# A hybrid decoder layer on one core: the gate additions of the third token tile move from the clear turns into the one-hot turns

## The chip, the cores and the metric

The kernel runs on one core of one Trainium2 chip. The metric is the device time of one execution in microseconds; a kernel's time is the median of several runs. The span is the time between the first and the last instruction that the profiler recorded in one execution; the execution itself lasts a little longer.

## The reference, cut to what matters

One decoder layer works on 512 tokens of 1024 numbers. Its first half (attention and RWKV mixing) plays no part here. Its second half retrieves, for each token and each of 8 heads, 16 of 16384 single-neuron experts, and adds them up:

```
q = (hf @ wq).reshape(T, PEER_HEADS, 2, PEER_HALF)
s = jnp.einsum('thcd,hcnd->thcn', q, subkeys)
sv, si = lax.top_k(s, PEER_TOPK)
cand = sv[:, :, 0, :, None] + sv[:, :, 1, None, :]
fv, fpos = lax.top_k(cand.reshape(T, PEER_HEADS, 256), PEER_TOPK)
gates = jax.nn.softmax(fv, axis=-1)
u = jnp.take(U, ic, axis=0)
act = jax.nn.gelu(jnp.einsum('chkd,cd->chk', u, xc), approximate=False)
vv = jnp.take(V, ic, axis=0)
y = jnp.einsum('chk,chkd->cd', gc * act, vv)
```

## The kernel before, in words

The 512 tokens are four tiles of 128. For the first three tiles every expert is computed densely: the activations of all 16384 experts, times a dense gate that is zero except for the picked experts, times V. For the fourth tile the 128 picks of each token (8 heads of 16) are fetched as rows of U and V.

**Turns of the expert scores.** `emit_experts` walks over 32 groups of four expert tiles. In each step of a group TensorE transposes the next U tile (`turn`, L1561), multiplies the present one by the tokens in 24 matmuls (`product`, L1581), and ScalarE and VectorE copy, split and evacuate. Turns 0 to 9 also route the tokens. Turns 10 to 25 (`SPREAD` to `CLEAR`) are the **one-hot turns**, `BLOCKS` = 16 of them: here the dense gates of tiles 1 and 2 are built, step by step, from one-hot matrices that VectorE makes (`hot_step`, L2233 and L2238) and TensorE multiplies (L2000, after its product). Turns 26 to 30 (`CLEAR` to `LAST`) are the **clear turns**, without one-hot work; the last group follows, and then the products with V (L2017 to L2019).

**Picked rows.** GpSimd fetches them (`fetch`, L1639): for one turn three U rows per token (four in a clear turn) into `wide`/`uraw`, then as many V rows into `vsel`. VectorE forms a `dot` with each U row (L1646) at steps 0 and 1 of the turn, and adds each weighted V row (`add`, L1665) at steps 2 and 3. A U buffer is fetched anew only after its dot, a V buffer only after its add. A dot that finds its rows missing holds up what stands behind it on VectorE: the one-hot matrices of the next step, for which TensorE waits at L1996.

**Additions.** The dense gates of tile 3 are not built from one-hots. GpSimd writes them by 128 indirect DMAs that add in HBM (`put_gates`, L1898, 128 numbers each, one for each head and rank). Two DMAs of one head never meet in an element, those of different heads can; so ahead of a head's first addition GpSimd waits until all 16 of the head before have landed (L1897):

```
for at in islice(picks_of, n):
    h, k = divmod(at, TOPK)
    if h and k == 0:
        pool.wait_ge(put[h - 1], 16 * TOPK)
```

GpSimd works through one written-out list: six additions in turn 9, then for each one-hot turn three U rows, three additions (the argument `between` of `fetched`), three V rows and four additions; then in the clear turns four U rows, four V rows and 4, 4, 2, 0 and 0 additions. SyncE loads the dense gates (`load_gates`) only after the additions of every head have landed and the activations of turn 30 have been stored. TensorE, VectorE and ScalarE have loops of their own and meet GpSimd at semaphores alone.

Of the kernel before, what the change touches and what calls it, by code (L numbers as in the profile page):

```python
# [24 lines left out]
BLOCKS = 16  # L25
# [1655 lines left out]
def emit_experts(nc, bank, banks, sem, v):  # L1681
# [10 lines left out]
    with ctx:  # L1692
# [176 lines left out]
        @block.gpsimd  # L1869
        def _(pool):  # L1870
            pool.iota(iota[:, :], pattern=[[1, P]], base=0, channel_multiplier=0,
                      allow_small_or_imprecise_dtypes=True).then_inc(iota_up, 1)
            pool.iota(token[:, :], pattern=[[0, 1]], base=0, channel_multiplier=1,
                      allow_small_or_imprecise_dtypes=True).then_inc(iota_up, 1)
            def query_rest(i, c):

                pool.wait_ge(wqh_up[c], START + i + 1)
                pool.wait_ge(q_up, START + 2 * i + (c - 1))
                pool.tensor_tensor(wql[c][:, :, :], wq[c][:, :, :], wqh[c][:, :, :].bitcast(F32), ALU.subtract)\
                    .then_inc(wql_up[c], 1)  # L1880
            for c in range(2):
                query_rest(0, c)
            with pool.Fori(0, ROUTED - 1) as i:
                for s in range(4):
                    scores.remainder(pool, i, s)
                    if s in (1, 2):
                        query_rest(i + 1, s - 1)
            grid = added.rearrange("i j (t o) -> (i j t) o", o=1)
            picks_of = iter(range(HEADS * TOPK))

            def put_gates(n):
# [6 lines that stand above are left out]
                    pool.indirect_dma_start(out=grid, out_offset=bass.IndirectOffsetOnAxis(  # L1898
                        ap=places[:, at:at + 1], axis=0), in_=FV[:, NT - 2, h, k:k + 1], in_offset=None,
                        compute_op=ALU.add).then_inc(put[h], 16)  # L1900
            with pool.Fori(ROUTED - 1, SPREAD - 1) as i:
                for s in range(4):
                    scores.remainder(pool, i, s)
            for s in range(4):
                scores.remainder(pool, SPREAD - 1, s)
                if s == 1:
                    pool.wait_ge(places_up, START + 1)
                    pool.wait_ge(gate_up, START + 1)
                put_gates(2 if s else 0)
            scores.remainder(pool, SPREAD, 0)  # L1910

            def fetched(first, c, done, back, between=0):

                for k in range(c):
                    if done + k >= back:
                        pool.wait_ge(sel.dot_up, START + done + k - back + 1)
                    sel.fetch(pool, sel.usel[first + k], sel.rows[0], done + k, sel.us_in[first + k])
                put_gates(between)
                for k in range(c):
                    if done + k >= back:  # L1920
                        pool.wait_ge(sel.y_up, START + 1 + done + k - back + 1)
                    sel.fetch(pool, sel.vsel[first + k], sel.rows[1], done + k, sel.vs_in[first + k])
            pool.wait_ge(picks_up, START + 1)
            for i in range(BLOCKS):
                fetched(0, 3, 3 * i, 3, 3)
                put_gates(4)
            pool.wait_ge(scores.ul_up, START + 4 * SPREAD + 1)
            for i in range(LAST - CLEAR):
                fetched(0, 4, LATER + 4 * i, 3 if i == 0 else 4)
                put_gates((4, 4, 2, 0, 0)[i])  # L1930
            assert next(picks_of, None) is None
            for g in range(1, LAST):
                fetched(2 * ((g - 1) % 2), 2, SECOND + 2 * (g - 1), 4)
# [438 lines left out]
```

## Time and profile before

| what | value |
|---|---|
| median of 3 runs | 1929.4 us (1927.38 to 1935.56) |
| the profiled execution | 1922.31 us |
| its span | 1920.6 us |
| TensorE matmuls busy | 1805.5 us, 94% of the span |
| VectorE busy | 1415.9 us, 74% |
| GpSimd busy | 784.9 us, 41% |
| ScalarE busy | 713.4 us, 37% |

The profiled execution is 7.1 us below the median of the runs. A busy time is the sum of an engine's instructions. GpSimd's time for a DMA is only the time in which it writes the transfer's descriptors; when the data has landed is read from what waited for it. The one-hot turns lie between about 855 and 1242 us of the span, the clear turns between 1242 and 1344 us.

### The profile page before, as it was taken

How to read it: one execution, taken by the hardware profiler on the slowest of the kernel's cores; microseconds unless marked ns; L12 is line 12 of the kernel's file. 1: busy time of each engine (PE TensorE's matmuls, PEld its weight loads, DVE VectorE, ACT ScalarE, POOL GpSimd, SP SyncE). 2: the span in 40 equal slices, each digit the busy share in tenths (PEclk: the TensorE clock that was granted, in tenths of full speed). 3: DMA queues.
4: the chain of work that ended last, by engine and by line, in shares of the span. 5: the costliest groups of instructions: out<-in, count | busy, mean ns of one | idle time of the engine just before them, and what ended most of it. 6: DMA issues, size and time to landing. Idle time of an engine off the chain costs nothing.

```text
span 1920.6 us, 32273 instructions
## 1 busy us (share of the span) xinstructions
PE 1805.5 (94%) x10195; PEld 1591.3 (83%) x10195; DVE 1415.9 (74%) x2906; ACT 713.4 (37%) x1284; POOL 784.9 (41%) x575
## 2 busy tenths in 40 slices
PE   3999899999879999999999999989899999999996
PEld 2677688886479999999999999989888888888885
DVE  6886556664838787858787877767588888888887
ACT  2342334441244545552333333322333333333331
POOL 5012522230043443478787877775133233333310
PEclk8999899999989999999999999999999999999998
DMA  8741600003523433359999999999799999999981
GB/s 309 258 147 33 175 1 1 1 1 137 214 85 113 136 109 131 116 159 264 277 305 302 304 294 287 304 325 361 279 409 381 351 356 356 355 355 354 354 294 72
DMA packets 284604, 435.15 MB, mean 227 GB/s; under 512 B 103970, under 2 KB 193412, under 8 KB 284548
## 3 DMA queue, kind: packets, MB, share of 16 engines
q1 hardware_dynamic: 229252, 300.12, 46.1%
q0 software_dynamic: 55296, 134.31, 21.1%
q8 instruction: 31, 0.51, 0.1%
q14 instruction: 25, 0.20, 0.0%
HBM read 379.77 MB, written 54.59 MB: 226 GB/s over the span
## 4 chain that ended last, share of the span: by engine, by line
PE 44%; POOL 4%; DMA 3%; issue 2%; DVE 2%; another core or an unknown queue 0%; ACT 0%; SPq 0%; DVEq 0%; ACTq 0%
PE bank L1581 13%; PE bank L2017 9%; PE bank L2019 9%; PE bank L2018 9%; POOL added L1898 3%; PE bank L1561 3%; PE bank L2000 2%; DMA wide<-in_peer_u,picks 1%; POOL wide L1639 1%; DMA added<-FV,last 1%; POOL vsel L1639 1%; DMA gadded<-added 1%; DMA vsel<-in_peer_v,picks 0%; DVE n_stats L1337 0%; DVE wide L2337 0%
## 5 line engine op out<-in xcount | busy, mean ns | idle before, releaser
L1581 PE MATMUL bank<-hh,uh 128*128 128x384 f32 x1024 | 355.8, 348 | 0.4 <-issue 0.4
L1581 PE MATMUL bank<-hl,uh 128*128 128x384 f32 x1024 | 344.1, 336 | 0.0
L2017 PE MATMUL bank<-vh,wh 128*128 128x512 f32 x768 | 298.8, 389 | 3.1 <-DVE wl L2296 3.1
L2019 PE MATMUL bank<-vh,wl 128*128 128x512 f32 x768 | 298.8, 389 | 0.0
L2018 PE MATMUL bank<-vl,wh 128*128 128x512 f32 x768 | 298.8, 389 | 0.0
L1639 POOL DMA_INDIRECT vsel<-in_peer_v,picks x128 | 143.8, 1123 | 260.3 <-DVE gt L1665 240.5
L2122 ACT ACTIVATE vh<-vraw 128x1024 fp32r<-128x1024 f32 x128 | 135.9, 1062 | 282.2 <-PE bank L2019 265.3
L1898 POOL DMA_INDIRECT added<-FV,last x128 | 213.4, 1667 | 60.7 <-issue 36.8
L2293 DVE TENSOR_TENSOR vl<-vraw,vh 128x1024 fp32r<-128x1024 f32 x128 | 156.5, 1223 | 72.1 <-ACT vh L2122 71.7
L1581 PE MATMUL bank<-hh,ul 128*128 128x384 f32 x1024 | 198.7, 335 | 0.5 <-POOL ul L1604 0.5
L1639 POOL DMA_INDIRECT wide<-in_peer_u,picks x108 | 138.5, 1283 | 144.7 <-DVE wide L1646 120.7
L1581 PEld LDWEIGHTS bank<-hh,uh 128*128 128x128 f32 x1024 | 193.9, 189 | 0.9 <-issue 0.9
L1581 PEld LDWEIGHTS bank<-hl,uh 128*128 128x128 f32 x1024 | 194.0, 189 | 0.0
L1581 PEld LDWEIGHTS bank<-hh,ul 128*128 128x128 f32 x1024 | 179.3, 188 | 0.8 <-POOL ul L1604 0.8
L1665 DVE SCALAR_TENSOR_TENSOR gt<-vsel,wsel,gt 128x1024 f32<-128x1024 f32 x128 | 164.2, 1283 | 12.6 <-DMA vsel<-in_peer_v,picks 5.2
L1612 DVE TENSOR_TENSOR ul<-bank,uh 128x512 fp32r<-128x512 f32 x174 | 112.4, 686 | 82.8 <-ACT uh L1589 55.4
L2017 PEld LDWEIGHTS bank<-vh,wh 128*128 128x128 f32 x768 | 144.1, 188 | 33.3 <-DVE vl L2293 3.5
L2019 PEld LDWEIGHTS bank<-vh,wl 128*128 128x128 f32 x768 | 144.1, 188 | 30.1
L2018 PEld LDWEIGHTS bank<-vl,wh 128*128 128x128 f32 x768 | 144.1, 188 | 29.8
L1561 PE MATMUL bank<-ident,urows 128*128 128x128 f32 x1024 | 136.6, 277 | 22.4 <-DVE ul L1612 12.3
L1604 POOL TENSOR_TENSOR ul<-uraw,uh 128x1024 fp32r<-128x1024 f32 x41 | 101.3, 2470 | 137.2 <-ACT uraw L1596 137.2
L1589 ACT ACTIVATE uh<-bank 128x512 fp32r<-128x512 f32 x256 | 145.6, 606 | 22.2 <-PE bank L1561 18.3
(342 smaller groups left out, 3147.6 us busy)
## 6 DMA issues: line engine op xcount, KB each, us to landing
urows<-in_peer_u SPq DMA_DIRECT2D x128, 512.0 KB, 6.3
vraw<-in_peer_v SPq DMA_DIRECT2D x128, 512.0 KB
scored<-act_out SPq DMA_DIRECT2D x128, 192.0 KB
act_in<-scored SPq DMA_DIRECT2D x128, 192.0 KB
gates<-SS SPq DMA_DIRECT2D x16, 1024.0 KB
gtile<-gates SPq DMA_DIRECT2D x32, 512.0 KB
wt<-in_w_in SPq DMA_DIRECT2D x19, 512.0 KB
wq<-in_peer_wq SPq DMA_DIRECT2D x18, 512.0 KB, 3.8
```

The costliest lines, as they stand in the source:

```text
L1561: last = pe.transpose(self.banks[2 + h][:, k * P:(k + 1) * P], self.u[s][:, (4 * h + k) * P:(4 * h + k + 1) * P], self.ident[:, :])
L1581: last = pe.matmul(bank, u[:, k, :], h[:, k, 0:TD], start=(n == 0), stop=(n == 3 * KD - 1))
L1589: act.activation(self.uh[s % 2][:, 4 * h:4 * h + 4, :], self.banks[2 + h][:, :].rearrange("p (k e) -> p k e", k=4), ACT.Copy)\
L1612: dve.tensor_tensor(self.ul[s % 2][:, 4 * h:4 * h + 4, :], self.banks[2 + h][:, :].rearrange("p (k e) -> p k e", k=4), self.uh[s % 2][:, 4 ...
L1639: pool.indirect_dma_start(out=into[:, :], out_offset=None, in_=row, in_offset=bass.IndirectOffsetOnAxis(ap=self.picks[:, at:at + 1], axis=0))\
L1665: dve.scalar_tensor_tensor(out=self.y[:, :], in0=self.vsel[k][:, :], scalar=self.wsel[:, k:k + 1], in1=self.y[:, :], op0=ALU.mult, op1=ALU ...
L1898: pool.indirect_dma_start(out=grid, out_offset=bass.IndirectOffsetOnAxis(ap=places[:, at:at + 1], axis=0), in_=FV[:, NT - 2, h, k:k + 1], ...
L2017: pe.matmul(b, wh[s][:, cols], vh[s][:, half], start=first, stop=False)
L2018: pe.matmul(b, wh[s][:, cols], vl[s][:, half], start=False, stop=False)
L2019: last = pe.matmul(b, wl[s][:, cols], vh[s][:, half], start=False, stop=stop)
L2122: act.activation(vh[s][:, :], vraw[s][:, :], ACT.Copy).then_inc(vh_up, 1)
L2293: dve.tensor_tensor(vl[s][:, :], vraw[s][:, :], vh[s][:, :].bitcast(F32), ALU.subtract)\
```

## The change

The 16 one-hot turns issue 122 instead of 112 additions: fourteen turns with 3 + 5, then one with 3 + 4 and one with 3 + 0. The clear turns issue none. The order of the additions among themselves stays, and so does every other instruction.

```diff
             for i in range(BLOCKS):
                 fetched(0, 3, 3 * i, 3, 3)
-                put_gates(4)
+                put_gates(5 if i < BLOCKS - 2 else 4 * (BLOCKS - 1 - i))
             pool.wait_ge(scores.ul_up, START + 4 * SPREAD + 1)
             for i in range(LAST - CLEAR):
                 fetched(0, 4, LATER + 4 * i, 3 if i == 0 else 4)
-                put_gates((4, 4, 2, 0, 0)[i])
```

Two places of GpSimd's list show it. `L1898` is an addition, `L1639` into `wide` a fetch of U rows and into `vsel` one of V rows; `put4_4` is the counter of the fifth head's landed additions (the other names are counters of dots and adds). First the wait of the sixth head for the fifth, before:

```order
L1639 DMA wide<-in_peer_u,picks 128x1024 [waits xt_up_1] x3
L1898 DMA added<-FV,last 2097152x1 x3
L1639 DMA vsel<-in_peer_v,picks 128x1024 [waits ada_summed_1] x3
L1898 DMA added<-FV,last 2097152x1
L1898 DMA added<-FV,last 2097152x1 [waits put4_4]
L1898 DMA added<-FV,last 2097152x1 x2
```

and in the changed kernel:

```order
L1639 DMA wide<-in_peer_u,picks 128x1024 [waits xt_up_1] x3
L1898 DMA added<-FV,last 2097152x1 x2
L1898 DMA added<-FV,last 2097152x1 [waits put4_4]
L1639 DMA vsel<-in_peer_v,picks 128x1024 [waits ada_summed_1] x3
L1898 DMA added<-FV,last 2097152x1 x5
```

The wait has moved from the second group of additions to the third addition of the first group. With eight additions in a turn all seven of these waits stand there, in every second turn from the second to the fourteenth; before, they stood at seven different places of a turn.

Then the end of the one-hot turns and the first clear turns, before:

```order
L1639 DMA vsel<-in_peer_v,picks 128x1024 [waits ada_summed_1] x3
L1898 DMA added<-FV,last 2097152x1 x4
L1639 DMA wide<-in_peer_u,picks 128x1024 [waits xt_up_1,ada_in21_1]
L1639 DMA wide<-in_peer_u,picks 128x1024 [waits xt_up_1] x2
L1639 DMA uraw<-in_peer_u,picks 128x1024 [waits xt_up_1]
L1639 DMA vsel<-in_peer_v,picks 128x1024 [waits ada_summed_1] x4
L1898 DMA added<-FV,last 2097152x1 x4
L1639 DMA wide<-in_peer_u,picks 128x1024 [waits xt_up_1] x3
```

and in the changed kernel:

```order
L1639 DMA vsel<-in_peer_v,picks 128x1024 [waits ada_summed_1] x3
L1639 DMA wide<-in_peer_u,picks 128x1024 [waits xt_up_1,ada_in21_1]
L1639 DMA wide<-in_peer_u,picks 128x1024 [waits xt_up_1] x2
L1639 DMA uraw<-in_peer_u,picks 128x1024 [waits xt_up_1]
L1639 DMA vsel<-in_peer_v,picks 128x1024 [waits ada_summed_1] x4
L1639 DMA wide<-in_peer_u,picks 128x1024 [waits xt_up_1] x3
```

The four additions at the end of the last one-hot turn and the four between the first and the second clear turn's fetches are gone.

## Rows read from the trace of the kernel before

**Rows 1.** Chain that ended last, one-hot stretch: start us, us, what.

```profile
956.15 1.01 POOL wide L1639
957.46 6.88 DMA wide<-in_peer_u,picks
...
967.68 1.15 PE bank L2000 x8
...
973.88 0.89 PE bank L2000 x8
...
1241.31 0.89 PE bank L2000 x8
1242.20 0.89 PE bank L1561 x8
```

**Rows 2.** Waits of TensorE, 850 to 1245 us: total us, times, longest.

```profile
PE bank L2000 <- DVE SS L2238: 4.8, 2, 2.5
```

**Rows 3.** Groups on GpSimd, 857.7 to 1238.2 us: count, busy us, mean ns, idle before.

```profile
L1898 POOL DMA_INDIRECT added<-FV,last x112 | 187.0, 1670 | 56.2 <-issue 32.3 <-DMA added<-FV,last 23.9
L1639 POOL DMA_INDIRECT vsel<-in_peer_v,picks x48 | 55.7, 1161 | 14.6 <-issue 14.6
L1639 POOL DMA_INDIRECT wide<-in_peer_u,picks x48 | 52.4, 1091 | 14.5 <-issue 14.5
```

**Rows 4.** GpSimd in order of time: first U fetch of three turns.

```profile
857.72 1.28 POOL L1639 DMA_INDIRECT wide<-in_peer_u,picks  x1 [0.16 <-issue]
...
1191.29 1.01 POOL L1639 DMA_INDIRECT wide<-in_peer_u,picks  x1 [0.30 <-issue]
...
1238.25 1.01 POOL L1639 DMA_INDIRECT wide<-in_peer_u,picks  x1 [0.30 <-issue]
```

**Rows 5.** Waits of GpSimd, 850 to 1245 us.

```profile
POOL added L1898 <- DMA added<-FV,last: 23.9, 6, 6.5
```

**Rows 6.** GpSimd in order of time: three heads' last addition, the next head's first.

```profile
889.32 1.55 POOL L1898 DMA_INDIRECT added<-FV,last  x1 [0.30 <-issue]
...
895.88 1.60 POOL L1898 DMA_INDIRECT added<-FV,last  x1 [1.10 <-DMA added<-FV,last]
...
943.60 1.56 POOL L1898 DMA_INDIRECT added<-FV,last  x1 [0.30 <-issue]
951.63 2.30 POOL L1898 DMA_INDIRECT added<-FV,last  x1 [6.47 <-DMA added<-FV,last]
...
1051.92 1.57 POOL L1898 DMA_INDIRECT added<-FV,last  x1 [0.30 <-issue]
1055.30 1.55 POOL L1898 DMA_INDIRECT added<-FV,last  x1 [1.81 <-DMA added<-FV,last]
```

**Rows 7.** Chain that ended last, first clear turn.

```profile
1259.52 1.60 POOL added L1898
...
1267.00 1.01 POOL wide L1639
...
1268.31 8.90 DMA wide<-in_peer_u,picks
```

**Rows 8.** TensorE in order of time, clear turns: transposes that open a step.

```profile
1267.77 1.25 PE L1561 MATMUL bank<-ident,urows 128*128 128x128 f32 x8
...
1279.13 1.97 PE L1561 MATMUL bank<-ident,urows 128*128 128x128 f32 x8 [5.93 <-DVE ul L1612]
...
1286.82 1.04 PE L1561 MATMUL bank<-ident,urows 128*128 128x128 f32 x8
...
1296.90 1.04 PE L1561 MATMUL bank<-ident,urows 128*128 128x128 f32 x8
...
1308.93 1.03 PE L1561 MATMUL bank<-ident,urows 128*128 128x128 f32 x8
```

**Rows 9.** Busy time by stretch: us, PE, PEld, DVE, ACT, POOL, granted clock, DMA, GB/s.

```profile
1280.00:1284.00 4.00, 4.00 (x16) 4.00 (x15) 3.87 (x8) 1.40 (x3) 3.45 (x2) 0.50 1.03 391
```

## The prediction

> **What bounds the kernel now.** TensorE is busy for 94% of the span, so the first view to read is the chain of work that ended last, and in it the places where it leaves TensorE. In the one-hot turns it does so once. Up to 957.46 us the chain runs on GpSimd, through fetches and additions one behind the other; then a U fetch lands, VectorE's late dots let the one-hot matrices go, and TensorE takes them at 967.68 [rows 1]. From there to 1242.20 the chain is TensorE alone: the 45 steps from 973.88 to 1241.31 take 5.94 us each, 23.77 a turn. The waits of TensorE say the same: two of 2.4 us on average in the whole stretch [rows 2]. So GpSimd sets the pace until the fifth one-hot turn and TensorE afterwards, and the question is how near GpSimd stays.
>
> The groups on GpSimd answer that. With 0.30 us between instructions an addition takes 1.670 + 0.30 = 1.97 us, a V fetch 1.46, a U fetch 1.39 [rows 3]. A turn of seven additions and six fetches is 7 x 1.97 + 3 x 1.46 + 3 x 1.39 = 22.35 us, 1.4 less than TensorE's turn. But GpSimd also stood still for 23.9 us, six times, until a head's additions had landed [rows 5]; less the ordinary 0.30 that is 22.1. Sixteen turns of 22.35 and 22.1 us make 379.7; from its first U fetch at 857.72 to the first of the clear turns at 1238.25 it took 380.5 [rows 4]. TensorE's sixteen turns are 380.3. The two engines are in balance, so any work put on GpSimd here shows.
>
> In the clear turns the chain leaves TensorE again: four additions from 1259.52 on stand ahead of the next turn's U fetches at 1267.00, the fetch issued at 1268.31 lands 8.9 us later [rows 7], and TensorE stands still for 5.93 us [rows 8].
>
> **The change, part by part.** No instruction is added or removed; ten additions move to an earlier place in GpSimd's list. No other queue is moved past.
>
> 1. *One more addition in fourteen turns.* 22.35 + 1.97 = 24.32 us a turn, before any wait. That is above TensorE's 23.77, so the cover that hid GpSimd's work is gone and GpSimd leads throughout.
>
> 2. *The seven waits for landed additions.* All now stand behind the second addition after the U fetches, with nothing between a head's last addition and the wait. The rows price such a wait from both sides. From the start of a head's last addition to the next head's first it took 3.38 us at the best place (1051.92 to 1055.30) and 8.03 at the worst (943.60 to 951.63) [rows 6]. Without a wait it would be 1.87, so the wait is worth 1.5 to 6.2. The mean of the six: 22.1 us idle, and at 889.32 three V fetches stood between and hid another 3.9 (6.56 less 1.87 is 4.7, of which only 1.10 less 0.30 shows as idle); 26.0 over six is 4.3. I take **4.3**. The place nearest to the new ones is the one at 889.32, where GpSimd leads as it will then, and its 4.7 is close to this; the short wait at 1051.92 falls where TensorE leads.
>
> 3. *The end of the one-hot turns.* The last of the seven waits falls in the fourteenth turn. The fifteenth turn's first U fetch then starts at 857.72 + 14 x 24.32 + 7 x 4.3 = 1228.3 us, against 1191.29 [rows 4]. Where GpSimd leads, TensorE takes the second step's one-hots 967.68 - 956.15 = 11.5 us after a turn's first U fetch [rows 1], so at 1239.8. The fifteenth turn issues seven additions and the sixteenth three, so from here TensorE is the slower one: six steps of 5.94 and the 0.89 of the last one-hots lead to the clear turns at 1276.4, against 1242.20: **34.2 us later**. TensorE's pauses of some 4 us in every second turn also cost clock. After the clear turns' 5.93 us pause it was granted 0.50, that is 1.2 of 2.4 GHz [rows 9], and the step from 1279.13 to 1286.82 took 7.69 us where 5.04 is normal [rows 8]. Inside the stretch this is paid while TensorE would wait for GpSimd anyway; after its last pause it counts, between 0 and 2.65. I take half, **1.3**.
>
> 4. *The clear turns without additions.* The U fetches of the second clear turn come four additions (7.5 us) earlier, more than the 5.93 us pause they caused. The step from 1267.77 to 1279.13 took 11.36 us instead of 5.04, the slow step after it 7.69, and the two from 1296.90 to 1308.93 together 12.03 instead of 10.08 [rows 8]: 6.3 + 2.65 + 1.95 = **10.9 us back**. The last 1.95 I count as a consequence of the first pause; without it 9.0 come back. GpSimd enters the clear turns with its fetches further ahead than before (three additions in the sixteenth turn instead of seven), so its late one-hot turns do not follow it there. What is late next is the load of the dense gates behind turn 30; it was not waiting for additions, so it moves with TensorE and costs what it cost.
>
> 5. *V fetches.* In the turns with a wait they come 4.3 us later, and the first add may wait for them. VectorE and TensorE then stand still a little earlier, and the next turn's dots, which GpSimd also issues 4.3 later, find that time already spent. I cost this at nothing; if it were not covered, it would lie within the upper bound of the wait.
>
> **The sum.** +34.2 + 1.3 - 10.9 = +24.6 us. The profiled execution took 1922.3 us, which gives 1946.9; the median of the runs shown is 7.1 above it, so the forecast is **1954 us**, 1.3% slower. With the wait at 1.5, no loss of clock and all of 10.9 back the sum is 34.2 - 19.6 - 10.9 = +3.7 (1933); with 6.2, 2.65 and 9.0 it is 34.2 + 13.3 + 2.65 - 9.0 = +41 (1971).
>
> **The rivals.**
>
> *Quick landings: not slower.* The place is the wait at L1897. If a head's last addition landed right behind its issue, little would be lost: at 2.2 us a wait the sum is +9.9, and below 0.8 it turns negative. For it: at 1051.92 the wait was worth only 1.5, and with longer turns the transfers are spread thinner. Against it: the two other places cost 4.7 and 6.2, and the addition is issued right behind three U fetches, of which one needed 6.88 us to land in the stretch where GpSimd led [rows 1]. At 1.5 it gives 1933 us. The Trainium skill's page "DMA: Bandwidth & Descriptors", section "Anatomy of one DMA — SWDGE (gpsimd) path", has a rule of this kind: a fixed cost of about 2.0 us plus the bytes. By it an addition of 512 bytes would land 2.0 us after its issue, an estimate from that page's figure, the wait would be worth 0.1 and the kernel would take 1923 us. The trace does not bear it out at the places where GpSimd waited: even the best stands at 3.38 [rows 6].
>
> *TensorE keeps the lead: faster.* If GpSimd's lateness were absorbed by fetches issued ahead, only the 10.9 us of the clear turns would show: 1918 us. Against it stands that the U buffers are single, one set a turn, and that TensorE already waited twice with seven additions a turn [rows 2].
>
> *The clear turns give nothing back.* If the pause near 1273 came from busy transfers (the DMA engines' share is 1.03 at 1280 us [rows 9]) and not from the additions, it would stay: +35.5, 1965 us. Against it: the additions stand in the chain directly ahead of the late fetches [rows 7].
>
> That the change would not do what it says is excluded by GpSimd's list, which shows the additions and the waits in their new places.
>
> **How the numbers follow.** The forecast (waits of 2.2 us and more, clear turns give back) gets 0.74, quick landings 0.13, TensorE's lead 0.03, no gain in the clear turns 0.10. A measurement of this kernel can tell about 0.5%, 9.6 us, from no change. Slower by more: 0.74 + 0.10, and a little of the quick landings, 0.85. Within it: the rest of the quick landings, 0.12. Faster: 0.03. The range reaches from the shortest wait (1933, with the median's own spread 1935) to the longest (1971): 1935 to 1970 leaves out less than 2 in 10.
>
> **What would show it.** In the changed kernel GpSimd's first U fetches of a turn should stand alternately some 24.3 and 28.6 us apart; six or seven waits for landed additions, 30 us in all beyond the ordinary gaps, should appear; TensorE should wait for one-hots in about every second turn, and the one-hot turns should end near 1276 us. The clear turns' steps should then be 5.04 us without the pause. The forecast is wrong if the waits at L1898 add up to under 15 us, if TensorE runs the one-hot turns at 23.8 us, or if a pause of some 6 us stays in the clear turns.

## The result and the profile after

The changed kernel took **1957.8 us** (median of 4 runs, 1953.16 to 1958.85); the kernel before, now with a fourth run, took 1928.4. The ratio is 1.0136, with a 95% interval from 1.0105 to 1.0167: slower by 1.4%, where 1954 and 1.3% were forecast. The profiled execution took 1956.95 us, its span is 1955.2, 34.6 longer than before. Lines below the edit have numbers smaller by one in the changed kernel: the one-hot matmuls are L1999 (L2000 before), VectorE's one-hots L2232 and L2237; L1898, L1639, L1561 and L1581 are as they were.

GpSimd's waits between 850 and 1290 us, against [rows 5]:

```profile
POOL added L1898 <- DMA added<-FV,last: 42.1, 7, 6.4
```

Seven waits for landed additions instead of six, and 42.1 us instead of 23.9. Two of the seven places, as GpSimd in order of time shows them (start, duration, line, operation, idle time ahead of it), against [rows 6]:

```profile
886.50 1.57 POOL L1898 DMA_INDIRECT added<-FV,last  x1 [0.30 <-issue]
894.49 1.83 POOL L1898 DMA_INDIRECT added<-FV,last  x1 [6.42 <-DMA added<-FV,last]
...
1099.72 1.04 POOL L1639 DMA_INDIRECT wide<-in_peer_u,picks  x1 [0.31 <-issue]
1101.07 1.60 POOL L1898 DMA_INDIRECT added<-FV,last  x1 [0.30 <-issue]
1102.97 1.60 POOL L1898 DMA_INDIRECT added<-FV,last  x1 [0.30 <-issue]
1110.87 1.55 POOL L1898 DMA_INDIRECT added<-FV,last  x1 [6.29 <-DMA added<-FV,last]
```

From the start of a head's last addition to the next head's first it takes 7.99 and 7.90 us here, 6.73 at the shortest of the seven places and 8.42 at the longest; their mean is 7.67. The shape is the same at each: three U fetches, the head's last two additions, then nothing to do.

The groups on GpSimd over fourteen one-hot turns, 854.6 to 1233.6 us, against [rows 3]:

```profile
L1898 POOL DMA_INDIRECT added<-FV,last x112 | 190.8, 1704 | 74.1 <-DMA added<-FV,last 42.1 <-issue 32.0
L1639 POOL DMA_INDIRECT vsel<-in_peer_v,picks x42 | 45.5, 1083 | 12.8 <-issue 12.8
L1639 POOL DMA_INDIRECT wide<-in_peer_u,picks x42 | 43.0, 1025 | 12.7 <-issue 12.7
```

Work and gaps without the waits: 190.8 + 45.5 + 43.0 + 32.0 + 12.8 + 12.7 = 336.8, with the ordinary gap of 0.30 at the seven waits 338.9, which is 24.2 us a turn (forecast 24.32). That is 0.4 more than TensorE needs for a turn, and the waits come on top.

The first U fetch of the one-hot turns, of their fifteenth turn and of the clear turns, against [rows 4]:

```profile
854.62 1.28 POOL L1639 DMA_INDIRECT wide<-in_peer_u,picks  x1 [0.16 <-issue]
...
1233.69 1.08 POOL L1639 DMA_INDIRECT wide<-in_peer_u,picks  x1 [0.30 <-issue]
...
1270.16 1.79 POOL L1639 DMA_INDIRECT wide<-in_peer_u,picks  x1 [0.30 <-issue]
```

Fourteen turns took 379.07 us, against 333.57 before (857.72 to 1191.29). TensorE's waits between 850 and 1290 us, against [rows 2]:

```profile
PE bank L1999 <- DVE SS L2237: 26.0, 12, 7.2
PE bank L1999 <- issue: 9.5, 2, 6.1
```

TensorE now stands still ahead of its one-hot matmuls 14 times for 35.5 us, where it waited twice for 4.8. Twelve of these pauses end with VectorE's one-hots; for the other two the profile names no releaser. The chain that ended last shows the same hand over, late in the one-hot turns (start, duration, what), against [rows 1]:

```profile
1231.56 1.82 POOL added L1898
...
1233.69 1.08 POOL wide L1639
...
1235.08 7.51 DMA wide<-in_peer_u,picks
...
1245.61 1.49 PE bank L1999 x8
...
1253.43 0.89 PE bank L1999 x8
...
1283.13 0.89 PE bank L1999 x8
1284.03 0.87 PE bank L1561 x8
```

Up to 1235 us the chain is GpSimd's list, one addition behind the other; before, it left GpSimd at 957.46 for the rest of the one-hot turns. TensorE leads only from 1245.61 on. The clear turns follow at 1284.0, 41.8 us later than the 1242.20 of [rows 1].

TensorE in the clear turns, transposes that open a step, against [rows 8]:

```profile
1283.86 1.04 PE L1561 MATMUL bank<-ident,urows 128*128 128x128 f32 x8
1288.91 1.03 PE L1561 MATMUL bank<-ident,urows 128*128 128x128 f32 x8
...
1309.14 1.04 PE L1561 MATMUL bank<-ident,urows 128*128 128x128 f32 x8
...
1314.54 1.25 PE L1561 MATMUL bank<-ident,urows 128*128 128x128 f32 x8 [0.17 <-issue]
...
1321.90 1.25 PE L1561 MATMUL bank<-ident,urows 128*128 128x128 f32 x8 [1.22 <-DVE ul L1612]
...
1402.89 1.62 PE L1561 MATMUL bank<-ident,urows 128*128 128x128 f32 x8 [4.85 <-DVE ul L1612]
```

The pause of 5.93 us is gone, and a step takes 5.05. Two steps, at 1309.14 and 1314.54, still take 5.40 and 7.36 instead, 2.7 us over the normal. In the second of them ScalarE, which copies the next U tile for TensorE, stands still for 7.43 us, where some 3.5 are usual. The kernel before has a wait of the same kind between its steps at 1296.90 and 1308.93. First the line before, then the line in the changed kernel:

```profile
1300.82 0.49 ACT L1620 ACTIVATE act_out<-bank 128x384 f32<-128x384 f32 x1 [6.70 <-DMA x_kept<-x]
...
1319.77 0.49 ACT L1620 ACTIVATE act_out<-bank 128x384 f32<-128x384 f32 x1 [7.43 <-DMA x_kept<-x]
```

By the kernel (L1619, `a_sent`) this instruction waits until earlier activations have been stored from its buffer; the transfer's name in the line is the profile's inference.

**Where the time went.** The one-hot turns began 3.1 us earlier (854.62 against 857.72) and took 44.9 longer. The clear turns with the step behind them take 119.0 us (1283.86 to 1402.89) where they took 128.3 (1242.04 to 1370.32): 9.3 back. What follows takes 2.0 longer (552.3 against 550.3). -3.1 + 44.9 - 9.3 + 2.0 = +34.5, the difference of the two spans. The medians differ by less, 29.4, since the profiled execution of before lay 6 us below its median and that of the changed kernel 1 us.

### The profile page after: what moved, and what is told of

It reads as the page before. It is cut to its first block, busy times and chain, and to the rows that moved or that the text cites. A ratio compares the mean times of both kernels' runs of the same rounds, so it can differ in the third digit from the quotient of the medians.

```text
span 1955.2 us, 32273 instructions
## 1 busy us (share of the span) xinstructions
PE 1817.0 (93%) x10195; PEld 1599.9 (82%) x10195; DVE 1415.8 (72%) x2906; ACT 713.1 (36%) x1284; POOL 783.9 (40%) x575
## 4 chain that ended last, share of the span: by engine, by line
PE 33%; POOL 14%; issue 4%; DMA 4%; DVE 1%; another core or an unknown queue 1%; ACT 0%; SPq 0%; DVEq 0%; ACTq 0%
POOL added L1898 9%; PE bank L2016 9%; PE bank L2017 9%; PE bank L2018 9%; PE bank L1581 5%; DMA added<-FV,last 3%; POOL vsel L1639 2%; POOL wide L1639 2%; PE bank L1561 1%; DMA gadded<-added 1%; DMA wide<-in_peer_u,picks 0%; PE bank L1999 0%; DVE n_stats L1337 0%; DVE wide L2336 0%
## 5 line engine op out<-in xcount | busy, mean ns | idle before, releaser
L1581 PE MATMUL bank<-hh,uh 128*128 128x384 f32 x1024 | 358.2, 350 | 0.0
L1581 PE MATMUL bank<-hl,uh 128*128 128x384 f32 x1024 | 345.7, 338 | 0.4 <-issue 0.4
L1639 POOL DMA_INDIRECT vsel<-in_peer_v,picks x128 | 143.2, 1118 | 270.0 <-DVE gt L1665 244.2
L1898 POOL DMA_INDIRECT added<-FV,last x128 | 216.8, 1694 | 78.6 <-DMA added<-FV,last 42.1
L1581 PE MATMUL bank<-hh,ul 128*128 128x384 f32 x1024 | 198.8, 335 | 0.5 <-POOL ul L1604 0.5
L1581 PEld LDWEIGHTS bank<-hh,uh 128*128 128x128 f32 x1024 | 195.8, 191 | 0.6 <-issue 0.5
L1581 PEld LDWEIGHTS bank<-hl,uh 128*128 128x128 f32 x1024 | 195.6, 191 | 0.1
L1639 POOL DMA_INDIRECT wide<-in_peer_u,picks x108 | 135.8, 1257 | 142.6 <-DVE wide L1646 118.9
L1581 PEld LDWEIGHTS bank<-hh,ul 128*128 128x128 f32 x1024 | 179.2, 188 | 0.9 <-POOL ul L1604 0.8
L1646 DVE SCALAR_TENSOR_TENSOR wide<-wide,htok 128x1024 f32<-128x1024 f32 x108 | 130.0, 1220 | 64.9 <-DMA wide<-in_peer_u,picks 58.6
L1561 PE MATMUL bank<-ident,urows 128*128 128x128 f32 x1024 | 139.6, 281 | 16.1 <-PEq L1776 8.9
```

Of the source, the lines that this page charges most:

```text
L1561: last = pe.transpose(self.banks[2 + h][:, k * P:(k + 1) * P], self.u[s][:, (4 * h + k) * P:(4 * h + k + 1) * P], self.ident[:, :])
L1581: last = pe.matmul(bank, u[:, k, :], h[:, k, 0:TD], start=(n == 0), stop=(n == 3 * KD - 1))
L1639: pool.indirect_dma_start(out=into[:, :], out_offset=None, in_=row, in_offset=bass.IndirectOffsetOnAxis(ap=self.picks[:, at:at + 1], axis=0))\
L1646: dve.scalar_tensor_tensor(out=self.usel[k][:, :], in0=self.usel[k][:, :], scalar=1.0, in1=self.htok[:, :], op0=ALU.mult, op1=ALU.mult, ac ...
```

## The experiments

The theory: GpSimd leads the one-hot turns, and what the change costs there is the seven uncovered waits, less the clear turns' gain. The rivals: the eighth addition alone is the cost (the waits lie in time that GpSimd would have lost anyway), or the clear turns' pause has nothing to do with the additions. Experiments 1 to 4 ran beside the kernel before at 1927.7 us, 5 to 7 on another chip beside it at 1926.5. The changed kernel was measured beside the kernel before at 1928.4, so a difference between an experiment and the changed kernel can be off by some 2 us for that alone.

### 1. The changed kernel with fetches behind a head's last addition (e1_split_2_6)

Still eight additions a turn, but two ahead of the V fetches and six behind them. A head's last addition then stands ahead of the three V fetches, and the wait behind them.

```diff
-                fetched(0, 3, 3 * i, 3, 3)
-                put_gates(5 if i < BLOCKS - 2 else 4 * (BLOCKS - 1 - i))
+                fetched(0, 3, 3 * i, 3, 2)
+                put_gates(6 if i < BLOCKS - 2 else (4, 2)[i - BLOCKS + 2])
```

> The changed kernel with eight additions a turn split 2 + 6 instead of 3 + 5, so that three V fetches stand between a head's last addition and the wait for it. Theory (the seven waits are the main cost, 5.7 us each in the changed kernel): the fetches, 4.4 us, hide most of each, some 1.3 us stays; 7 x 4.4 = 31 us less than the changed kernel, so about 1927 us. Rival (the eighth addition itself, or the traffic of more additions, is the cost, the waits only show it): at most 5 us less, 1950 us or more.

Measured: 1933.7 us, 1.0024 of before (1.0005 to 1.0042), 24 us less than the changed kernel. One of its seven waits, on GpSimd in order of time:

```profile
1091.45 1.78 POOL L1898 DMA_INDIRECT added<-FV,last  x1 [0.30 <-issue]
1093.54 1.00 POOL L1639 DMA_INDIRECT vsel<-in_peer_v,picks  x1 [0.30 <-issue]
1094.85 0.95 POOL L1639 DMA_INDIRECT vsel<-in_peer_v,picks  x1 [0.30 <-issue]
1096.11 1.28 POOL L1639 DMA_INDIRECT vsel<-in_peer_v,picks  x1 [0.30 <-issue]
1099.53 2.49 POOL L1898 DMA_INDIRECT added<-FV,last  x1 [2.15 <-DMA added<-FV,last]
```

and its waits for landed additions, 850 to 1290 us:

```profile
POOL added L1898 <- DMA added<-FV,last: 14.5, 7, 2.5
```

The additions land no sooner: from the last one to the next head's first it takes 8.08 us here, 8.11 as the mean of the seven, against 7.67. But 4 of them are now filled with fetches that have to be issued anyway. So 27.6 us of idle time (42.1 less 14.5) went, and 24 us of the kernel's time. Not all of that is the same time: fourteen turns take 361.5 us instead of 379.1, which is 17.6 less, since a turn without its wait took 24.9 us, not 24.2, with an addition of 1785 ns on average. The clear turns without the two slow steps give some more. The kernel is 7 us slower than expected for the longer turn. So the uncovered waits are most of the change's 29 us, and the "eighth addition alone" falls.

### 2. No waits at all (e2_two_grids)

The heads write alternately to two arrays, so a head waits for the one two ahead of it, which has landed long since. Nobody reads the second array: the kernel leaves the odd heads' gates out of the third tile's sum.

```diff
...
-                    if h and k == 0:
-                        pool.wait_ge(put[h - 1], 16 * TOPK)
-                    pool.indirect_dma_start(out=grid, out_offset=bass.IndirectOffsetOnAxis(
+                    if h >= 2 and k == 0:
+                        pool.wait_ge(put[h - 2], 16 * TOPK)
+                    pool.indirect_dma_start(out=grids[h % 2], out_offset=bass.IndirectOffsetOnAxis(
...
```

> The changed kernel with the additions of odd heads sent to a second array in HBM that nobody reads, so that a head waits for the head before the last one, which landed long ago; the gates of the odd heads are left out of the third tile's sum. Theory: all seven waits are gone, GpSimd's turn is 24.3 us against TensorE's 23.77, the one-hot turns end some 4 us later than in the kernel before and the clear turns give 9 to 11 back: about 1923 us, 5 below the kernel before. Rival (the eighth addition or the traffic costs): 1950 us or more.

Measured: 1929.8 us, 1.000 of before (0.9983 to 1.0016). No wait for landed additions is left. The groups on GpSimd over fourteen turns, 853.6 to 1205 us:

```profile
L1899 POOL DMA_INDIRECT added<-FV,last x58 | 102.2, 1762 | 17.7 <-issue 17.7
L1899 POOL DMA_INDIRECT odd<-FV,last x54 | 94.1, 1743 | 16.5 <-issue 16.5
L1640 POOL DMA_INDIRECT vsel<-in_peer_v,picks x42 | 51.4, 1224 | 12.8 <-issue 12.8
L1640 POOL DMA_INDIRECT wide<-in_peer_u,picks x42 | 43.9, 1046 | 12.7 <-issue 12.7
```

They make 351.3 us, 25.1 a turn, where the changed kernel's issues make 24.2. Taking 40 us of waiting away thus gave 28, since the issues are longer here. That they are longer because GpSimd waits less is not shown: in experiment 7, with seven additions a turn and 3.6 us of waiting, the mean addition takes 1.69 us. The longer turns are 14 x 0.8 = 11 us over what was reckoned, more than the 7 by which the expectation missed. The eighth addition without waits leaves the kernel as fast as before: the one-hot turns end at 1254.0, 12 us later, and the clear turns with the step behind them take 116.2 us instead of 128.3. From the first U fetch to their end the one-hot turns take 16 us longer than before, in the changed kernel 44.9: some 29 go with the waits, 16 stay with the ten earlier additions and their longer issues.

### 3. The clear turns' additions left out (e3_no_clear_adds)

The one-hot turns of the kernel before, and no addition behind them: ten of the last head's sixteen gates are left out, and SyncE waits for ten landings less.

```diff
...
-                put_gates((4, 4, 2, 0, 0)[i])
...
```

> The kernel before without the ten additions of the clear turns, which are left out altogether (ten of the last head's sixteen gates are missing in the third tile's sum). Theory: the 5.9 us pause of the second clear turn and the slow clock behind it go, and with it the late steps after it: 9 to 11 us less than the kernel before, about 1918 us. Rival (the pause comes from busy transfers and not from the additions): 1926 to 1929 us.

Measured: 1920.5 us, 0.9955 of before (0.9936 to 0.9975), 7.2 us less. Every step of the clear turns takes 5.04 to 5.07 us; here TensorE around the place where the 5.93 us pause stood:

```profile
1264.61 1.03 PE L1561 MATMUL bank<-ident,urows 128*128 128x128 f32 x8
1269.65 1.04 PE L1561 MATMUL bank<-ident,urows 128*128 128x128 f32 x8
1274.71 1.03 PE L1561 MATMUL bank<-ident,urows 128*128 128x128 f32 x8
```

The clear turns with the step behind them took 116.3 us instead of 128.3. The pause came from the additions, and the rival "the clear turns give nothing back" falls. Of the 12 us in the profile, 7.2 show in the medians.

### 4. The clear turns' additions one turn later (e4_clear_later)

The same ten additions, none in the first clear turn, and three of five between the U and the V fetches of the next two.

```diff
-                fetched(0, 4, LATER + 4 * i, 3 if i == 0 else 4)
-                put_gates((4, 4, 2, 0, 0)[i])
+                fetched(0, 4, LATER + 4 * i, 3 if i == 0 else 4, (0, 3, 3, 0, 0)[i])
+                put_gates((0, 2, 2, 0, 0)[i])
```

> The kernel before, its one-hot turns untouched, with the ten additions of the clear turns moved to the second and third clear turn, three between U and V fetches and two behind the V fetches. Theory: GpSimd waits there for VectorE's dots and adds, so they cost nothing, and the pause of the second clear turn goes: 8 to 11 us less than the kernel before, about 1919 us. Rival (ten additions cost wherever they stand in the clear turns): 1926 to 1929 us.

Measured: 1923.3 us, 0.9974 of before (0.9956 to 0.9992): 4.4 us less, about half of what was expected. Its profiled execution took 1930.3 us, more than its median, and in that one the last head's wait made the first clear turn's U fetch late and TensorE stood still for 2.9 us there, so the profile does not say where the other half went. The median shows that some of the gain needs no further addition in the one-hot turns: the ten need only not stand ahead of the second clear turn's U fetches.

### 5. A second wait in each head of the kernel before (e8_double_waits)

Seven additions a turn, as before; each of the first seven heads also waits for its first eight additions ahead of its ninth.

```diff
+                    if h < HEADS - 1 and k == TOPK // 2:
+                        pool.wait_ge(put[h], 16 * (TOPK // 2))
```

> The kernel before, seven additions a turn and the clear turns as they are, with seven more waits for landed additions: each of the first seven heads also waits for its first eight before its ninth. Theory (the waits cost what they take, once GpSimd leads): five of the seven stand inside a group and cost 5 to 6 us each, the other two little; GpSimd falls some 28 us behind, of which the slack it had left, about 5 us, is hidden: about 1951 us. Rival (the eighth addition in a turn is what made the changed kernel slow): 1928 to 1932 us.

Measured: 1944.4 us, 1.0103 of before (1.0063 to 1.0143), 17.9 us more. GpSimd's waits, 850 to 1290 us:

```profile
POOL added L1900 <- DMA added<-FV,last: 46.0, 12, 7.1
```

Six more waits, and 46.0 - 23.9 - 6 x 0.30 = 20.3 us more of idle time beyond the ordinary gaps: nine tenths of it show. With seven additions a turn, waits alone make the kernel slower. The waits are shorter than those of the changed kernel, 3.5 us each beyond the gap in the mean of all twelve, and below the 5 to 6 that the expectation took for the new ones; so the time stayed below it.

### 6. The changed kernel with VectorE's picked-row work cut short (e6_short_dots)

The additions of experiments 1 and 2 were longer than those of before or of the change, and the instruction itself had not been changed. In the trace of the changed kernel the long additions stand beside certain instructions of VectorE. Here GpSimd:

```profile
1008.95 1.60 POOL L1898 DMA_INDIRECT added<-FV,last  x1 [0.31 <-issue]
1010.86 2.59 POOL L1898 DMA_INDIRECT added<-FV,last  x1 [0.30 <-issue]
1013.75 1.54 POOL L1898 DMA_INDIRECT added<-FV,last  x1 [0.30 <-issue]
```

and VectorE in the same time:

```profile
1010.71 1.28 DVE L1665 SCALAR_TENSOR_TENSOR gt<-vsel,wsel,gt 128x1024 f32<-128x1024 f32 x1 [4.39 <-issue]
1011.91 0.68 DVE L2232 TENSOR_TENSOR SS<-iota,last 128x512 f32<-128x512 f32 x1
1012.51 1.11 DVE L2237 TENSOR_SCALAR SS<-iota,last,st 128x128 f32<-128x128 f32 x4
1013.54 1.28 DVE L1612 TENSOR_TENSOR ul<-bank,uh 128x512 fp32r<-128x512 f32 x2
```

The addition at 1008.95 is done before VectorE starts and takes 1.60. The one at 1010.86 lies wholly beside an `add` and the one-hots and takes 2.59. The one at 1013.75 lies for the most part beside L1612, whose input `bank` is in PSUM, and takes 1.54. Not every such neighbour costs as much: the next addition, at 1015.60, lies beside two `add`s and takes 1.82. The experiment cuts each `dot` and each `add` to 16 of 1024 columns, so the fourth tile's result leaves out the other columns.

```diff
-        dve.scalar_tensor_tensor(out=self.usel[k][:, :], in0=self.usel[k][:, :], scalar=1.0, in1=self.htok[:, :],
+        dve.scalar_tensor_tensor(out=self.usel[k][:, 0:16], in0=self.usel[k][:, 0:16], scalar=1.0, in1=self.htok[:, 0:16],
...
-        dve.scalar_tensor_tensor(out=self.y[:, :], in0=self.vsel[k][:, :], scalar=self.wsel[:, k:k + 1],
-                                 in1=self.y[:, :], op0=ALU.mult, op1=ALU.add).then_inc(self.y_up, 1)
+        dve.scalar_tensor_tensor(out=self.y[:, 0:16], in0=self.vsel[k][:, 0:16], scalar=self.wsel[:, k:k + 1],
+                                 in1=self.y[:, 0:16], op0=ALU.mult, op1=ALU.add).then_inc(self.y_up, 1)
```

> The changed kernel with VectorE's dots and adds for the picked rows cut to 16 of their 1024 columns (the fourth tile's result leaves out the other columns). It asks why an addition's issue takes 1.54 us at its shortest and 1.70 in the mean. Theory (GpSimd's issue is stretched while VectorE runs instructions that work in SBUF alone): the mean addition falls to 1.58 to 1.64 us and the mean V fetch from 1.08 to about 1.0, GpSimd's turn by about 1 us; with the dots' own time some 10 to 15 us less than the changed kernel, 1943 to 1948 us; the waits for landed additions stay at 40 us. Rival (the issue is stretched by full transfer queues): the mean addition stays at 1.68 us or more.

Measured: 1939.7 us (8 runs, 1918.4 to 1946.0), 1.0048 of before (1.0013 to 1.0083), 18 us less than the changed kernel. GpSimd's additions, 858 to 1260 us:

```profile
L1898 POOL DMA_INDIRECT added<-FV,last x122 | 194.5, 1594 | 76.7 <-DMA added<-FV,last 41.6 <-issue 35.0
```

An addition fell from about 1.70 to 1.59 us, a U fetch from 1.03 to 1.00 and a V fetch from 1.08 to 1.02; the waits stayed (41.6 us, seven). Two executions with the same list differ by less: the one-hot turns of experiments 3 and 4 are those of the kernel before, and their additions take 1.71 and 1.70 us, against 1.67 there. The one-hot turns still end 26 us later than in the kernel before (1268.5). So how long GpSimd takes to issue depends on VectorE, and the waits do not. The shorter dots also reach the one-hots sooner; the run does not part that from the shorter issues, so not all of the 18 us are theirs.

### 7. Waits behind fetches, and the clear additions later (e5_waits_between)

The kernel before with experiment 4's clear turns. Still seven additions a turn, but in five turns another number of them stands ahead of the V fetches, chosen so that the heads' ends fall there and the fetches cover the waits.

```diff
-                fetched(0, 3, 3 * i, 3, 3)
-                put_gates(4)
+                between = {3: 5, 8: 2, 10: 4, 12: 6, 15: 1}.get(i, 3)
+                fetched(0, 3, 3 * i, 3, between)
+                put_gates(7 - between)
...
```

> As the kernel with the clear turns' additions moved to the second and third clear turn (e4), with seven additions in each one-hot turn, and in the five turns in which a head ends inside a group of additions the split between the two groups is shifted, so that V or U fetches always stand between a head's last addition and the wait. Theory (waits and the early clear additions are what GpSimd's place in the path costs): GpSimd stands still for under 10 us in the one-hot turns instead of 23.9, TensorE's pause in the fifth turn goes; 3 to 8 us less than e4's 1923.3, about 1917 us. Rival (TensorE alone sets these turns, the waits are hidden anyway): 1922 to 1925 us.

Measured: **1915.2 us** (6 runs, 1913.2 to 1918.0), 0.9935 of before (0.9909 to 0.9960). Its waits for landed additions, 850 to 1290 us:

```profile
POOL added L1898 <- DMA added<-FV,last: 3.6, 3, 1.8
```

Of 23.9 us of waiting 3.6 are left, TensorE waits for one-hots only at the first two turns (4.4 us in all), and the clear turns' pause is 0.2 us. Experiment 4 alone gave 4.4 us, this one gives 11.3, so some 7 come from covering the waits. This version beats both kernels, the changed one by some 40 us: 1.0136 and 0.9935 of the kernel before, each measured beside it.

## Why the prediction was right, and where a term was off

The direction and the mechanism held: GpSimd leads, its waits cost, and the clear turns give some back. The sum did not hold as well as the 1957.8 us beside the forecast of 1954 suggest. It was worked out for the profiled execution, as +24.6 us; the two profiled executions lie 34.6 apart. The miss of 10.0 is the waits (+9.9), the clear turns (+1.6), the end of the one-hot turns (+0.9) and what follows the clear turns, taken at nothing (+2.0), less an earlier start (3.1, which no part of the change explains) and shorter turns (1.4). That the medians lie only 3.8 us from the forecast is in part luck: the forecast added the 7.1 us by which the profiled execution of before lay below its median, and the changed kernel's lies only 0.9 below.

One thing the terms do not say: the kernel before waited too, 22.1 us against 40.0. GpSimd's turn was 1.4 us shorter than TensorE's, 23 us in sixteen turns, and that room hid the waits. The eighth addition took it away. So neither part is the cost by itself: eight additions without waits take 1929.8 us (experiment 2), seven additions with 20 us more of waiting 1944.4 (experiment 5).

*One more addition in fourteen turns.* Forecast 24.32 us a turn, measured 24.2. Right in this kernel. But the price of an addition, taken from [rows 3] as fixed, is not: 1.67 us before (1.70 and 1.71 in two other executions of that list), 1.70 in the change, 1.75 without waits, 1.79 with covered waits, 1.59 with little work on VectorE. The step would have missed by 11 us in experiment 2.

*The seven waits.* They stand where the prediction put them, and TensorE's pauses follow them. **Their price is the step that failed: 4.3 us each was forecast, 5.7 was measured** (42.1 less 7 x 0.30 is 40.0, over seven), 9.9 us more in all. The forecast averaged six places of before, from 1.5 to 6.2. It set the shortest, 1.5 at 1051.92, aside because TensorE led there, and took the 4.7 at 889.32 for the nearest because GpSimd led there. Who leads does not sort the places. Where GpSimd led, 943.60 cost 6.2; and where TensorE led, the kernel before also has long waits, from 1106.34 to 1113.95 and from 1160.63 to 1167.68, worth 5.7 and 5.2:

```profile
1106.34 1.60 POOL L1898 DMA_INDIRECT added<-FV,last  x1 [0.30 <-issue]
1113.95 1.56 POOL L1898 DMA_INDIRECT added<-FV,last  x1 [6.00 <-DMA added<-FV,last]
...
1160.63 1.54 POOL L1898 DMA_INDIRECT added<-FV,last  x1 [0.30 <-issue]
1167.68 1.54 POOL L1898 DMA_INDIRECT added<-FV,last  x1 [5.51 <-DMA added<-FV,last]
```

The one place of before with the neighbours of the new ones, a second addition behind three U fetches with nothing after it, is the short one at 1051.92. So the row that looked most alike was the worst guide, and its 3.38 us is not even steady. In experiment 3, with the same list up to there, the same place took 5.98:

```profile
1048.44 1.57 POOL L1898 DMA_INDIRECT added<-FV,last  x1 [0.30 <-issue]
1054.42 1.57 POOL L1898 DMA_INDIRECT added<-FV,last  x1 [4.41 <-DMA added<-FV,last]
```

In experiment 4 it took 5.83. The prices nearest to the measured one, 5.7 at 1106.34 and 6.2 at 943.60, belong to additions behind V fetches. Why the new places cost about as much, and not what 1051.92 did, stays open.

*The rival of quick landings.* It needed a wait of 2.2 us or less; the shortest of seven is worth 6.73 - 1.87 = 4.9. The Trainium skill's page "DMA: Bandwidth & Descriptors", section "Anatomy of one DMA — SWDGE (gpsimd) path", puts the fixed part of such a DMA at about 2.0 us; the trace disagrees at these places, with 6.7 to 8.4 us from one addition's start to the instruction that waits for it. That an addition queues behind the fetches issued just before it fits some rows: a U fetch took 7.51 us to land at 1235.08, and in the profiles of before and of experiments 3, 4 and 5 the first addition behind three V fetches took 7.6 to 8.9 us until the addition that waited for it, the third 3.8 to 7.1. Behind U fetches no such order shows, and a landing with no fetch near it was not tried.

*The end of the one-hot turns.* From the fifteenth turn's U fetch to TensorE's one-hots 11.9 us (forecast 11.5), and from that fetch to the clear turns 50.3 (forecast 49.4). The clock's 1.3 is 1.9 here: TensorE was granted 0.50 from 1247 to 1249 us, that is 1.2 of 2.4 GHz, after the last pause, which was 3.80 us long, and the first step behind it took 7.82 us (1245.61 to 1253.43) instead of 5.94. In all the clear turns start 41.8 us later, 35.5 forecast: the waits' +9.9 and this, less the 3.1 by which the stretch began earlier and 1.4 from the shorter turn.

*The clear turns.* Forecast 10.9 back, measured 9.3. The pause and the slow step behind it (6.3 + 2.65) went as foreseen, and experiment 3 shows that the additions made them. The last 1.95 was put down to the pause without a row that said so, and that was wrong: in those two steps stands ScalarE's wait of 6.70 us for a store, and the changed kernel, without the pause, has one of 7.43, with 2.7 us lost. The prediction's own 9.0 without this term is the nearer one. Experiment 1, with the same list in its clear turns, has no such wait, so that list alone does not make it; what made the store late stays open.

*TensorE keeps the lead* fell with 14 pauses for 35.5 us. *V fetches at nothing*: turns and waits account for the whole 379.1 us of fourteen turns (338.9 + 40.0), so no cost of late V fetches shows on GpSimd. The alternate spacing was there too, 23.9 and 29.8 us (medians of seven turns each) instead of 24.3 and 28.6.

## What to carry to other kernels

A wait for one's own DMA costs what its landing takes less what is issued between the two; so place the wait behind work that has to be issued anyway. Price a moved wait as a range: here neither the mean of all places nor the one row with the same neighbours gave its cost, and the same place of the same list took 3.38, 5.98 and 5.83 us in three executions. A forecast worked out from one profiled execution meets the medians only as far as the two executions lie alike among their runs. Where two engines are in balance to within a per cent, moving work off one stretch into the other uses up the room that hid the waits there, and a better order within each stretch (experiment 7) can give what the move could not.

## What was not expected of the hardware

GpSimd's issue of an indirect DMA is not of one length. An addition takes 1.54 us at the shortest, and up to 2.6 at places where VectorE runs dots, adds or one-hots, which read and write SBUF alone; beside L1612, which reads PSUM, one took 1.54. Cutting the dots and adds took the mean from 1.70 to 1.59 us (experiment 6). Which of VectorE's instructions lengthen an issue, and why not each time, is not shown. The Trainium skill's page "DMA: Bandwidth & Descriptors", section "SWDGE vs HWDGE vs iDMA", says that GpSimd writes its descriptors into SBUF and that VectorE can lock it out of that memory in one of its modes. The lengthened issues agree with an interference of this kind; in which mode VectorE's instructions ran, no run here shows.
